# Seven of the sixteen tiles of each seam transposed by DMA and modulated in place, the other nine by TensorE

### Which function is being tuned?

```python
for l in range(DEPTH):
    mod = cs @ w_mod[l] + b_mod[l]
    shift, scale, gate = jnp.split(mod[:, None, :], 3, axis=-1)
    h = rmsnorm(x, g_pre[l]) * (1 + scale) + shift
    ...
    y = mixer(h, ...) @ w_out          # the output projection is the mixer's last product
    x = x + gate * rmsnorm(y, g_post[l])
```

### Which lines change?

In each seam tiles 3 to 9 are no longer transposed by TensorE. Once VectorE has written the normed row of tile t, SyncE issues one DMA transposition of the whole row (128x2048 bf16, 512 KB) into A, in the same queue as the stores and loads of x. Ten units after the tile's last output unit ScalarE scales and shifts 7 feature blocks of A in place and VectorE the other 9. The row buffer is written again only after the transposition has landed. Tile 10 is transposed one unit later than before (50 instead of 49); the rest is as it was.

```diff
-TURNED.update({u + 6: t for u, (t, cg) in enumerate(OUT_UNITS) if cg == 3 and t >= 3 and u + 6 < 64})
+TURNED.update({50: 10, 53: 11, 57: 12})
+BY_DMA = range(3, 10)
+TURNED_DMA = {u + 10: t for u, (t, cg) in enumerate(OUT_UNITS) if cg == 3 and t in BY_DMA}
...
+        def wait_turned(eng, n, t):
+
+            if n >= 0 and t in BY_DMA:
+                eng.wait_ge(ld_turn[t % 3], (n, t))
+            else:
+                eng.wait_ge(mm, ("tr", n, t, 1))
...
@@ ScalarE, square_and_root @@
                 if t >= hring(n):
-                    act.wait_ge(mm, ("tr", n, t - hring(n), 1))
+                    wait_turned(act, n, t - hring(n))
...
@@ ScalarE @@
+            def modulated(n, t):
+                act.wait_ge(ld_turn[t % 3], (n, t))
+                act.wait_ge(dve_done, ("cols", n + 1))
+                for kc in range(7):
+                    h = A3[:, kc, t * 128:(t + 1) * 128]
+                    e.activation(out=h, in_=h, func=AF.Identity, bias=mc(0)[:, kc:kc + 1], scale=mc(1)[:, kc:kc + 1]
+                                 ).then_inc(act_done.h, act_done.up(("hT", n, t)))
...
                         if u in TURNED:
                             transposed(l, TURNED[u])
+                        if u in TURNED_DMA:
+                            modulated(l, TURNED_DMA[u])
...
@@ VectorE @@
+            def modulated(n, t):
+                dve.wait_ge(ld_turn[t % 3], (n, t))
+                dve.wait_ge(dve_done, ("cols", n + 1))
+                for kc in range(7, 16):
+                    h = A3[:, kc, t * 128:(t + 1) * 128]
+                    e.tensor_scalar(h, h, mc(1)[:, kc:kc + 1], mc(0)[:, kc:kc + 1], ALU.mult, ALU.add
+                                    ).then_inc(dve_done.h, dve_done.up(("hT", n, t)))
...
@@ SyncE, out_stage, at the end of each tile's round @@
                         load_x(l, t2 + 3)
+                    if l + 1 < DEPTH and t in BY_DMA:
+                        turn(l, t)
+
+            def turn(n, t):
+
+                sp.wait_ge(dve_done, ("h", n, t))
+                e.dma_start_transpose(out=A3[:, :, t * 128:(t + 1) * 128], in_=hrow(n, t)).then_inc(ld_turn[t % 3].h, ld_turn[t % 3].up((n, t), 16))
```

More of the change, by code:

```diff
@@ L503, in program @@
         ld_ug = [sema("ld_ug%d" % i) for i in range(2)]
+        ld_turn = [sema("ld_turn%d" % i) for i in range(3)]
         banks = Banks(tables, semas)
@@ L1206, in out_stage @@
                         transposed(l, TURNED[u])
+                    if l + 1 < DEPTH and u in TURNED_DMA:
+                        modulated(l, TURNED_DMA[u])
                     if l + 1 < DEPTH and u >= 1 and OUT_UNITS[u - 1][1] == 3:
```

### Where does the old version spend its time?

How to read it: one execution, slowest core, us unless ns; L and a number is a source line. 1 busy time by engine, 2 the same in 40 slices (tenths; PEclk the granted TensorE clock), 3 DMA queues, 4 the chain that set the end, 5 groups by cost and what they waited for, 6 DMA issues and landing times.

```text
span 4631.1 us, 66301 instructions; the slowest of 8 cores (4602.3 to 4631.1 us)
## 1 busy us (share of the span) xinstructions
PE 4333.8 (94%) x23990; PEld 2179.5 (47%) x24442; DVE 1884.0 (41%) x3415; ACT 1402.1 (30%) x2733; POOL 513.9 (11%) x771
## 2 busy tenths in 40 slices
PE   0899999998899999999999999999979999999998
PEld 0544444466444444444445444445654444444444
DVE  6554333024565433354654434401275552114543
ACT  0651001277454000122553200116764520002221
POOL 2001000023300000132000010001240000003300
PEclk9889999999999999999999999999999999999999
DMA  9669877343758866714472988734365585324263
GB/s 321 156 154 238 197 177 203 93 118 109 152 155 192 204 191 187 118 40 96 155 164 62 236 191 227 207 92 114 87 170 159 150 227 101 60 60 71 57 172 142
DMA packets 389487, 694.95 MB, mean 150 GB/s; under 512 B 85008, under 2 KB 314672, under 8 KB 345136
## 3 DMA queue, kind: packets, MB, share of 16 engines
q0 software_dynamic: 154928, 272.78, 30.3%
q1 hardware_dynamic: 234240, 417.92, 29.0%
HBM read 669.48 MB, written 159.60 MB: 179 GB/s over the span
## 4 chain that ended last, share of the span: by engine, by line
PE 83%; DMA 6%; DVE 5%; issue 3%; ACT 2%; POOL 0%; DVEq 0%; SPq 0%; ACTq 0%; POOLq 0%
PE PS L829 18%; PE PS L609 15%; PE PS L761 13%; PE PS L636 12%; PE PS L889 9%; PE PS L675 4%; PE PS L803 3%; PE PS L778 3%; PE PS L783 2%; DMA AR<-sg_w_out 1%; PE PS L579 1%; DMA AR<-ab_w_in 1%; DMA AR<-b_mod 1%; DMA A<-w_mod 1%; ACT AR L1079 1%
## 5 line engine op out<-in xcount | busy, mean ns | idle before, releaser
L609 PE MATMUL PS<-AR,A 128*128 128x512 bf16 x4003 | 887.4, 379 | 11.3 <-DMA AR<-sg_w_out 6.2
L829 PE MATMUL PS<-A,AR 128*128 128x512 bf16 x4010 | 881.8, 379 | 4.5
L761 PE MATMUL PS<-AR,A 128*128 128x512 bf16 x3010 | 660.8, 379 | 3.3
L829 PEld LDWEIGHTS PS<-A,AR 128*128 128x128 bf16 x4096 | 400.1, 98 | 480.0
L609 PEld LDWEIGHTS PS<-AR,A 128*128 128x128 bf16 x4096 | 398.5, 98 | 478.3 <-issue 9.3
L1079 ACT ACTIVATE AR<-PS 128x1024 bf16<-128x1024 f32 (+3 forms) x544 | 433.9, 817 | 187.8 <-PE PS L783 91.4
L761 PEld LDWEIGHTS PS<-AR,A 128*128 128x128 bf16 x3072 | 300.3, 98 | 361.7
L889 PE MATMUL PS<-AR,A 128*128 128x512 bf16 x1998 | 457.0, 379 | 2.6
L636 PE MATMUL PS<-A,AR 128*128 128x512 bf16 x2008 | 440.6, 379 | 2.1
L1248 DVE SCALAR_TENSOR_TENSOR AR<-AR,csF 128x2048 f32<-128x2048 f32 x150 | 351.8, 2345 | 193.2 <-DMA AR<-w_mod 191.7
L1487 DVE TENSOR_TENSOR AR<-PS,AR 128x512 bf16<-128x512 f32 x128 | 88.5, 692 | 590.6 <-ACT AR L1096 590.6
(11 more groups left out here) (120 smaller groups left out, 3395.9 us busy)
## 6 DMA issues: line engine op xcount, KB each, us to landing
AR<-w_mod POOLq DMA_DIRECT2D x96, 1024.0 KB, 10.3
AR<-w_mod SPq DMA_DIRECT2D x64, 1024.0 KB, 7.2
AR<-sg_w_in POOLq DMA_DIRECT2D x24, 2048.0 KB, 27.1
AR<-ab_w_in POOLq DMA_DIRECT2D x20, 2048.0 KB, 22.9
A<-w_mod POOLq DMA_DIRECT2D x32, 1024.0 KB, 20.0
AR<-x SPq DMA_DIRECT2D x32, 1024.0 KB, 9.0
XB<-AR SPq DMA_DIRECT2D x32, 1024.0 KB, 6.0
AR<-XB SPq DMA_DIRECT2D x32, 1024.0 KB, 8.0
```

Source lines behind the costliest of these rows:

```text
L609: ins = e.matmul(bank(b), A3[:, kc, t * 128:(t + 1) * 128], wv[:, kc, :], start=kc == 0, stop=kc == 15)
L761: ins = e.matmul(bank(b), A3[:, kc, t * 128:(t + 1) * 128], wv[:, kc, :], start=kc == 0, stop=kc == 15)
L829: ins = e.matmul(bank(b), wv[:, kc, cb * 128:(cb + 1) * 128], A3[:, kc, tg * 512:(tg + 1) * 512], start=kc == 0, stop=kc == 15)
```

### How fast was the old version?

| | |
|---|---|
| time, median of 3 | 4616.29 us (4614.33 to 4621.48) |
| the profiled execution | 4632.69 us |
| its span, slowest core (core 2) | 4631.1 us |
| TensorE matmuls busy | 4333.8 us, 94% |
| VectorE busy | 1884.0 us, 41% |
| ScalarE busy | 1402.1 us, 30% |
| chain of waits, share of TensorE | 83% |
| transposes into A (line 579), all tiles | 1024, busy 73.4 us |
| granted TensorE clock, eight cores | 0.986 to 0.994 |
| DMA moved | 694.95 MB, mean 150 GB/s |

### Did it help?

New time over old: 0.9965, so close to no change.

The changed kernel takes 4605.84 us in the median of 9 runs, against 4621.48 us for the kernel before in as many. The ratio is 0.9965, with a 95% interval of 0.9953 to 0.9977: 0.35% faster, 16 us. (Executions in which the cores of one die ran at a lower clock are left out of every ratio here; without those over 1.5% above the fastest of the same kernel, the medians are 4604.24 us of five and 4616.91 us of seven.) The profiled execution took 4605.84 us itself, with a span of 4604.3 us on its slowest core, core 6.

What follows compares the result with a forecast made beforehand. The prediction took TensorE to bound the seams: 21 tiles at about 1.0 us save 21 us, so 4616 - 21 = 4595 us, taken as 4597 us for queue frictions, with a range of 4586 to 4700 us.

Steps and rivals of the forecast that it cites:

- What bounds the seam: In the seams TensorE alternates output matmuls and 16 transposes a tile almost without idle time, in a period of 14.7 us.
- The price of a tile: TensorE's transposes in the seams: 1.11 and 0.89 us, about 1.0 us a tile, so 21 us for 21 tiles.
- The price of a transposition: SyncE's queue in the seams: 512 KB priced like the UG load, 4.9 us to landing, fitting a 5.7 us gap.
- The slow side: SyncE's queue: a 15 us transposition adds 135 us over three seams, about 4730 us; chance of slower by over 0.2%: 0.30.
- Scaling and shifting in place: ScalarE and VectorE in the seams: sixteen small operations a tile from SBUF, about 25 us after the row, off the path.
- The sum: Whole kernel: 4616 less 21 gives 4595 us, taken as 4597 us for small frictions in the queue.

### Why was the prediction right?

**What bounds the seam.** The prediction took TensorE for the bound, with all of its transposes on the path. Right, and this is the main cause of the 16 us: TensorE no longer spends 0.90 us on each of 21 tiles. With its transposes put back beside the DMA transpositions, and nothing else, the three seams went from 700.6 back to 720.2 us (718.9 before) and the time to 1.0013 of the kernel before. With four tiles a seam by DMA instead of seven, the first seam took 235.3 us, between 232.6 and 238.9 in proportion.

**The price of a tile.** The prediction put it at 1.0 us, the mean of 1.11 and 0.89 us from a tile's first transpose to the next output matmul, and the sum at 21 us. It was 0.90 us, and 18.9 us for the sum; the seams measured 18.3 (6.3 in the first and in the third, as 7 times 0.90 would have it, and 5.7 in the second, whose length differs by up to 4 us between cores). The 1.11 was misread. The row of output matmuls behind it counts 62 where a tile has 64, and the row behind 0.89 counts 63: in the former the first matmul is missing from the trace too, and the gap looks one matmul longer (0.22 us). Core 6 of the same execution has all 64:

```profile
1321.28 1.06 PE L579 MATMUL PS<-identb,AR 128*128 128x128 bf16 x16
1322.17 13.98 PE L609 MATMUL PS<-AR,A 128*128 128x512 bf16 x64
1335.98 1.06 PE L579 MATMUL PS<-identb,AR 128*128 128x128 bf16 x16
```

There the gap is 0.89 us each time, and the period of 14.71 us less 64 matmuls at 0.2158 us (13.81) gives 0.90.

**The price of a transposition.** The prediction took the nearest row, a 512 KB load written in 256-byte runs that lands in 4.9 us, found 5.7 us free in the queue beside the load of x (9.0 of 14.7 us) and expected no delay. The price and the outcome were right: the transpositions landed in 4.5 us (4.2 to 7.2), that load in 4.3 us in the same execution, and no engine waited for one. Without them, but with TensorE still relieved, the kernel took 0.9969 of the time before, against 0.9965 and, repeated beside it, 0.9976 with them, and the seams 699.8 against 700.6 us. The 5.7 us themselves came out of an incomplete sum: the same queue also stores x, 6.1 us in that stretch, and store and load together already exceed the period. It did no harm because the queue's transfers overlap: after the change a store (4.8 us), a load (6.9) and a transposition (4.5) landed within a period of 13.85 us, the transposition issued before the load of x had landed. That the gap sufficed was in this respect luck, not reckoning. The Trainium skill says in "Advanced Engine Details and Errata", section "X-Bar Transpose (TRN2)", that transposing DMAs are as fast as regular ones; by the 4.5 and 4.3 us this trace agrees. The Trainium skill in "VectorE: DVE Perf Modes", section "The three transpose paths", gives 1309 ns for one 128x128 block by DMA; sixteen in a row at that price would be an estimated 20.9 us for a tile, and the measured 4.5 us decides: that figure doesn't add up block by block.

**The slow side.** A transposition of 15 us would have let the queue fall behind by 9 us a tile and cost 135 us. At 4.5 us that condition never arose.

**Scaling and shifting in place.** Expected to stay off the path, and it did within the seam: 496 output matmuls run without a break beside them (107.1 us), and there is no idle time ahead of these operations. One effect was missed. ScalarE's and VectorE's work on tile 9 now falls together with tile 10's between the residual sums of tiles 11 and 12, and the store of tile 12 with the two loads of x behind it moves from 38.1 to 35.6 us ahead of the next projection. In each kernel with that delay some cores then waited up to 7 us for the second slab of weights, landed 26 us and more after its issue instead of 18 to 24; in the three kernels without it no core did. In the mean this gave back 1.4 and 0.9 us after the first and third seams. It isn't due to the DMA transpositions, as it stays without them. Whether the late loads of x cause it is open: they had landed 1.3 us or more before that slab was even issued in the changed kernel's first profile, so they could act only through the slab before it, if at all.

**The sum.** 4597 us was forecast as a gain of 19 us from 4616. The ratio of 0.9965 (0.9953 to 0.9977) is a gain of 16 us (11 to 22), and the changed kernel measured again gave 0.9976, 11 us. The profiles show 18.3 us in the seams less 2.3 behind them. So some 3 us of the 9 us between forecast and result are the smaller gain. For the other 6 the runs show no cause; the median of the kernel before alone moves by 5 us with the executions that are counted (4616.29 us of three, 4621.48 of nine).

### What carries over to other kernels?

Where TensorE bounds a stage, its small transposes cost their full time, and a DMA queue with idle gaps can take them over for nothing, as long as it still issues its other transfers in time and the consumer stands far enough behind. Don't add up times to landing to see whether they fit: here three transfers of 16 us in all fitted a period of 13.85 us, as they overlap. Read the price of such a piece from the period less the other work in it (14.71 - 13.81 us), not from one gap, and check the counts of the rows first. Two pieces of work that newly fall together on an engine with slack still shift its other duties: look for what they issue or release late in the stage, here a store and two loads, and for the weights that have to land next.

### What was not expected of the hardware?

- A DMA transposition holds SyncE's queue for 1.8 to 5.2 us at its issue (2.9 in the median); a plain load or store of x, twice the size, takes 0.32 to 0.34 us in the median, the load of UG, the same size, 0.36 us. It cost nothing here only because SyncE had that time.
- Scaling a 128x128 bf16 block in place from SBUF was hardly cheaper than copying it from PSUM: 310 against 337 ns on VectorE, 482 against 468 ns on ScalarE.
- The second slab of sg_w_in, 2 MB, lands 18.4 to 24 us after its issue in three kernels and up to 32.8 us in four others that differ from them by some 2 us in when 2 MB of x are loaded, though these loads land before it is issued in most cases. Which core of a pair is late changes from run to run; the cause is open.
